# Parts of the merged activations made during the last merge panels, and decay rates made at the third merge tile

**Profiler page.** The page is one execution under the profiler, slowest core; times in us unless marked ns, Lnnn a source line. Parts: engine busy times, 40 slices in busy tenths (PEclk is TensorE's granted clock), DMA queues, the critical chain, the costliest instruction groups (busy, mean ns, idle before and its releaser), DMA issues.

```text
span 3494.1 us, 38094 instructions
## 1 busy us (share of the span) xinstructions
PE 2382.4 (68%) x14750; PEld 2035.6 (58%) x14750; DVE 2875.2 (82%) x3467; ACT 1009.5 (29%) x1529; POOL 1259.2 (36%) x975
## 2 busy tenths in 40 slices
PE   8869999989899999999989899300044430003444
PEld 7859999988788888888989779200011110001111
DVE  7698867867886886887777857899999999998777
ACT  1404433434644544453565545100000000000000
POOL 6351101101110110110000000468866788887663
PEclk7779999989999999999999999655567665556777
DMA  9517968868796996896454245899999999999998
GB/s 362 211 25 284 343 241 297 328 242 286 263 324 242 325 326 240 316 324 210 157 170 133 83 159 188 326 383 427 427 427 427 407 427 425 427 427 427 427 427 346
DMA packets 223692, 1069.00 MB, mean 306 GB/s; under 512 B 24344, under 2 KB 30488, under 8 KB 157592
## 3 DMA queue, kind: packets, MB, share of 16 engines
q0 software_dynamic: 119808, 704.70, 50.6%
q1 hardware_dynamic: 103704, 361.87, 29.0%
HBM read 1062.80 MB, written 3.67 MB: 305 GB/s over the span
## 4 chain that ended last, share of the span: by engine, by line
PE 52%; DVE 18%; POOL 15%; DMA 9%; issue 4%; ACT 2%; DVEq 0%; SPq 0%; ACTq 0%
PE ps L593 52%; POOL wide L1734 6%; DMA wide<-in_up,idx_t 5%; DVE acts L2611 5%; POOL wide_b L1734 4%; POOL raws L1734 3%; DMA wide_b<-in_up,idx_t 2%; DVE wide L2539 1%; POOL a_acc L1734 1%; DMA a_raws<-in_ada 1%; DVE a_raws L2468 1%; DVE a_acc L1774 1%; DMA raws<-in_up,idx_t 1%; DVE a_raws L2465 1%; ACT acts L1274 1%
## 5 line engine op out<-in xcount | busy, mean ns | idle before, releaser
L593 PE MATMUL ps<-opa_both,w_hi 128*128 128x256 f32 (+1 forms) x5024 | 1153.8, 318 | 44.1 <-DVE opa_both L1833 23.9
L1750 DVE TENSOR_TENSOR raws_r<-raws,w_hi 128x1024 fp32r<-128x1024 f32 x607 | 729.2, 1224 | 286.0 <-ACT w_hi L1213 281.8
L593 PEld LDWEIGHTS ps<-opa_both,w_hi 128*128 128x128 f32 x5024 | 832.4, 194 | 107.2 <-issue 41.3
L593 PE MATMUL ps<-opa_both,raws_r 128*128 128x256 f32 x3152 | 883.4, 284 | 0.0
L1213 ACT ACTIVATE w_hi<-raws 128x1024 fp32r<-128x1024 f32 x607 | 637.8, 1057 | 710.8 <-PE ps L593 440.8
L593 PEld LDWEIGHTS ps<-opa_both,raws_r 128*128 128x128 f32 x3152 | 609.5, 193 | 7.4
L1649 POOL DMA_DIRECT2D a_raws<-in_ada x320 | 169.2, 529 | 1183.3 <-DVE a_acc L1774 925.8
L593 PE MATMUL ps<-opb_both,w_hi 128*128 128x512 f32 (+1 forms) x1952 | 578.3, 361 | 4.8 <-DVE opb_both L2434 4.8
L593 PE MATMUL ps<-opb_both,raws_r 128*128 128x256 f32 x1616 | 442.3, 282 | 0.0
L1774 DVE SCALAR_TENSOR_TENSOR a_acc<-a_raws,csil,a_acc 128x1024 f32<-128x1024 f32 x317 | 400.9, 1297 | 15.1 <-DMA a_raws<-in_ada 15.0
L593 PEld LDWEIGHTS ps<-opb_both,w_hi 128*128 128x128 f32 x1952 | 343.4, 190 | 57.2 <-DVE opb_both L2434 5.7
(11 more groups left out here) (438 smaller groups left out, 3411.1 us busy)
## 6 DMA issues: line engine op xcount, KB each, us to landing
raws<-in_w SPq DMA_DIRECT2D x607, 512.0 KB, 4.6
a_raws<-in_ada POOLq DMA_DIRECT2D x320, 512.0 KB, 5.8
a_raws<-in_ada SPq DMA_DIRECT2D x28, 512.0 KB, 8.5
raws<-in_ada SPq DMA_DIRECT2D x24, 512.0 KB, 9.5
acts<-in_ada SPq DMA_DIRECT2D x12, 512.0 KB, 7.8
x_res<-in_xT SPq DMA_DIRECT2D x1, 2048.0 KB, 12.6
out<-x_res SPq DMA_DIRECT2D x2, 1024.0 KB, 24.2
wide<-in_up,idx_t POOLq DMA_INDIRECT x109, 25.9
```

The lines of the kernel that those rows point to most:

```text
L593: return nc.tensor.matmul(out, lhs, rhs, start=start, stop=stop)
L1750: TT(w_lo[p % RAW].rearrange("p b n -> p (b n)"), raw[p % RAW], w_hi[p % HI][:, :, :].rearrange("p b n -> p (b n)").bitcast(F32), ALU.subt ...
```

**Starting point.**

| what | value |
|---|---|
| time, median of 3 runs | 3499.49 us (3492.52 to 3504.14) |
| span of the profiled execution | 3494.1 us |
| busy over the span: PE, DVE, ACT, POOL | 68%, 82%, 29%, 36% |
| mean granted TensorE clock | 0.818 |
| chain that ended last, by engine | PE 52%, DVE 18%, POOL 15%, DMA 9%, issue 4%, ACT 2% |
| last merge product to first output matmul | 753.14 to 762.42 us |

**Task.**

```python
merged = (jax.nn.sigmoid(ga) * (y_ssm @ w_proj_ssm[l])
          + jax.nn.sigmoid(gb) * (y_att @ w_proj_attn[l]))
x = x + g1 * (merged @ w_out[l])
h2 = rms_norm(x, norm_mlp_g[l]) * (1.0 + sc2) + sh2
x = x + g2 * (jnp.square(jax.nn.relu(h2 @ w_ff1[l])) @ w_ff2[l])
...
log_a = -LRU_C * r * jax.nn.softplus(-lam.astype(jnp.float32))   # second block
a = jnp.exp(log_a)
```

**Modification.** ScalarE makes the first three of the four high pieces at merge tile 15, after its second gate; VectorE makes the matching low pieces there. The fourth pieces stay behind the last merged tile. The decay rates move from behind the merge to merge tile 2. TensorE's wait for the last merged tile moves behind the first half panel of the output projection.

```diff
-            wait_freed(pe, GRP["out"] - 1)
+
+            def last_merged(j):
+
+                if j == 0:
+                    wait_freed(pe, GRP["out"] - 1)
+
             linear(PAN["out"], GRP["out"], opa, ready=("op", 16, 4), beat=0, swapped=True, sums=plain_sums(4),
-                   both=opa_both)
+                   between=last_merged, both=opa_both)
...
+            def merged_high(j):
+
+                s = slice(4 * j, 4 * j + 4)
+                wait_freed(act, GRP["merge"] + 4 * j + 3)
+                nc.scalar.activation(opa_hi[:, s, :], tmp[:, s, :], ACT.Copy).then_inc(S["nh"], 1)
+
...
+                if n == 15:
+                    for j in range(3):
+                        merged_high(j)
                 split_to(base + 6 + AHEAD)
-            wait_freed(act, GRP["out"] - 1)
-            for j in range(4):
-                s = slice(4 * j, 4 * j + 4)
-                nc.scalar.activation(opa_hi[:, s, :], tmp[:, s, :], ACT.Copy).then_inc(S["nh"], 1)
+            merged_high(3)
...
-            ops = [8]
-
-            def operand_lo(src):
-
-                for j in range(4):
-                    s = slice(4 * j, 4 * j + 4)
-                    dve.wait_ge(S["nh"], ops[0] + 1)
-                    TT(opa_lo[:, s, :], src[:, s, :], opa_hi[:, s, :].bitcast(F32), ALU.subtract).then_inc(S["op"], 1)
-                    ops[0] += 1
-
+            def merged_low(j):
+
+                s = slice(4 * j, 4 * j + 4)
+                dve.wait_ge(S["nh"], 8 + j + 1)
+                TT(opa_lo[:, s, :], tmp[:, s, :], opa_hi[:, s, :].bitcast(F32), ALU.subtract).then_inc(S["op"], 1)
...
+            def decay_rates():
+
+                room = kcr[:, :, :].rearrange("p a n -> p (a n)")
+                nl, e8, z8, s8, q8 = (room[:, 8 * i:8 * i + 8] for i in range(5))
+                link(TS(nl, col("lru_lam_2", 0, 8), -1.0, None, ALU.mult))
...
+                link(STT(sp4[:, :], nl, 4.0, s8, ALU.mult, ALU.add))
+
             for n in range(16):
                 base = PAN["merge"] + 6 * n
...
                 rest_to(base + 2 + AHEAD)
+                if n == 2:
+                    decay_rates()
                 if n == 3:
                     ada_cols(1)
                 ada_steps(q0, (q0 + q1) // 2)
                 rest_to(base + 4 + AHEAD)
                 ada_steps((q0 + q1) // 2, q1)
+                if n == 15:
+                    for j in range(3):
+                        merged_low(j)
                 rest_to(base + 6 + AHEAD)
...
-            ops[0] = 8
-            room = kcr[:, :, :].rearrange("p a n -> p (a n)")
-            nl, e8, z8, s8, q8 = (room[:, 8 * i:8 * i + 8] for i in range(5))
-            link(TS(nl, col("lru_lam_2", 0, 8), -1.0, None, ALU.mult))
...
-            link(STT(sp4[:, :], nl, 4.0, s8, ALU.mult, ALU.add))
-            operand_lo(tmp)
+            merged_low(3)
```

More of the change, by code:

```diff
@@ L2091, in take_out @@
                 TS(acts[:, h, qs], ps[:, 2 + u % 2, 0:P], 1.0, None, ALU.mult).then_inc(S["ov"], 1)
+            def decay_rates():
+                room = kcr[:, :, :].rearrange("p a n -> p (a n)")
+                nl, e8, z8, s8, q8 = (room[:, 8 * i:8 * i + 8] for i in range(5))
+                link(TS(nl, col("lru_lam_2", 0, 8), -1.0, None, ALU.mult))
+                link(TT(nl, nl, col("lru_lam_2", 0, 8), ALU.min))
+                exp(e8, nl, [vcx[:, 8 * i:8 * i + 8] for i in range(4)])
+                link(TS(z8, e8, 2.0, None, ALU.add))
+                link(V.reciprocal(z8, z8))
+                link(TT(z8, z8, e8, ALU.mult))
+                link(TT(q8, z8, z8, ALU.mult))
+                link(TS(s8, q8, 1.0 / 19, None, ALU.mult))
+                for d in (17, 15, 13, 11, 9, 7, 5, 3):
+                    link(STT(s8, s8, 1.0 / d, q8, ALU.add, ALU.mult))
+                link(TS(s8, s8, 1.0, 8.0, ALU.add, ALU.mult))
+                link(TT(s8, s8, z8, ALU.mult))
+                link(TS(nl, col("lru_lam_2", 0, 8), -1.0, 0.0, ALU.mult, ALU.max))
+                link(STT(sp4[:, :], nl, 4.0, s8, ALU.mult, ALU.add))
             for n in range(16):
```

**Forecast.** TensorE was taken to set the time around the change. Column sums starting 10.1 us earlier, less 0.5 us of starved TensorE at the third tile, save about 9.6 us: 3489.9 us, between 3481.0 and 3498.0.

**Effect.** Change in run time: -0.30%.

| | before | after |
|---|---|---|
| time, median | 3499.02 us (3492.52 to 3504.14) | 3487.64 us (3481.67 to 3494.31) |
| ratio, 95% interval | | 0.9970 (0.9961 to 0.9979) |
| profiled execution: time, span | span 3494.1 us | 3484.82 us, span 3482.6 us |
| PE, DVE, ACT, POOL busy | 68%, 82%, 29%, 36% | 68%, 83%, 29%, 36% |
| mean granted TensorE clock | 0.818 | 0.818 |

The kernel is faster by 0.3% (0.21 to 0.39%), 7 to 14 us. The time before was measured again beside the new kernel, in more executions, hence the slightly other median than in the first table.

What follows compares the result with a forecast made beforehand.

Steps and rivals of the forecast that it cites:

- the idle time as a whole: Between the last merge matmul and the first output matmul: TensorE idles 9.32 us before the change.
- The clock: First half panel of the output projection: 4.77 us at clock 0.50 before, 2.8 us at the higher clock after.
- the wait behind the half panel: TensorE ends the half panel at 755.9 us, then waits for the last merged tile until 757.0 us.
- take their 11 us and end at the lower clock as before: Column sums behind the half panel: start 10.1 us earlier, unchanged in length and final clock; the shift lasts to the end.
- The third tile: Third merge tile: the 7.0 us of decay rates barely fit into three panels of lead; 0.5 us of starved TensorE allowed.
- The rival: Decay rates and three low pieces starve TensorE, giving back 10.7 us; lower clock costs 2 us per place: 3504 us; no own chance.

**Why the prediction was right, and where its size was off.**

The forecast was 3489.9 us, 9.6 us faster; measured were 3487.64 us, 11.4 us faster by the medians and 10.5 us (7 to 14) by the ratio. Direction and mechanism held; two terms of the sum were off. The interval of the measured gain is 7 us wide, so the times confirm the sum only roughly, and the terms are read from traces.

**Main cause.** Before, TensorE idled 9.3 us between the last matmul of the merge and the first of the output projection, since VectorE finished the last merged tile, then made the decay rates (7.0 us) and then the first low piece (1.2 us) of the merged activations, which the projection takes in high and low parts, in four pieces. ScalarE had all four high pieces by 757.9 us and delayed nothing. After, the first three pieces exist when the merge ends, and TensorE goes straight on: 0.12 us between the two matmuls. The column sums, 64 one-column matmuls for the modulation behind the projection's first half panel (eight pairs of matmuls over merged tiles 0 to 7), start 10.83 us earlier, and by the norm behind the projection the gain is 12.4 us. It lasts to the end (span 11.5 us shorter).

**Which part of the change does it.** The early pieces. With them alone and the decay rates left behind the merge the kernel was as fast as with the whole change: ratio 0.9956 (0.9941 to 0.9972) against 0.9955 (0.9937 to 0.9973), side by side. The 7.0 us of decay rates then run beside 10 to 11.5 us of column sums on TensorE. With the decay rates moved alone TensorE still idled 4.11 us, and the column sums came 4.7 us sooner behind the last merge matmul, where the whole change made it 10.8 us and the early pieces alone 11.1 us (each from one trace; a second one gave 9.1 and 11.05 us). The times alone do not part the two: in the set of executions that had both, the decay rates moved alone gave 0.9977 (0.9964 to 0.9990) and the early pieces alone 0.9983 (0.9973 to 0.9993). It is the traces that do. The prediction took the idle time as a whole and didn't part them.

**The clock.** The prediction put 2.0 us of the gain to the first half panel, 4.77 us at the clock of 0.50 before, 2.8 us at 1.00 after. That held: it ran at 1.00. The cause is shown by the kernel before with its gap filled by unused matmuls: the half panel took 2.86 us there, with the same chain on VectorE. The Trainium skill, page "TensorE: Matmul & The Clock Gate", Part 1, says that a gate halves the array's clock after idleness and lets it run in full after activity; these runs agree, with 0.50 after 9.32 and 4.11 us of idling and 1.00 with the gap filled. The column sums do not fit that statement: there the clock fell to 0.50 with PE busy throughout in the profile (8.10 of 8.10 us in the kernel before), and the measurement decides.

**The step that was mis-sized: the wait behind the half panel.** The prediction had the last merged tile at 757.0 us, by adding VectorE's single durations, and a wait of 1.1 us (755.9 to 757.0). The tile came at 756.3 us: the chain began at 749.42 and not 749.6 us, and instructions in a row overlap by some 0.08 us (the third piece ends at 752.91, the first split starts at 752.83). Three low pieces took 3.49 us and not 3.7, two weight splits 2.35 and not 2.4, the products and sums 1.20 and not 1.3. The wait was 0.45 us, so the sums start 10.83 us earlier and not 10.1. It is no constant: in a second trace of the whole change it was 2.19 us. With the wait put back ahead of the half panel TensorE idled 3.08 us there, so placing it behind hides part of it, 2.7 us against the first trace and 0.95 us against the second. The column sums are its first user: they write the PSUM buffer in which the last product of the merge lay.

**The step that came out otherwise: the column sums "take their 11 us and end at the lower clock as before".** They ended at 0.50, but took 10.5 us up to the next panel and not 10.9, which makes the lead 11.25 us, and the clock came back 3.3 us behind them and not 5.5 us. There a pair of matmuls takes 0.64 instead of 0.35 us; once both kernels are at 1.00 again, the lead is 12.4 us. These 1.6 us are not shown to belong to the change: the stretch from the sums to the norm took 109.2 us before and 107.6 us after, but 110.8 us in the second trace of the same changed kernel. What differs is how long the clock stays at 1.00 before it falls, and so the sums took between 9.96 and 13.27 us behind the half panel from one trace to another.

**The third tile.** For the decay rates, moved to the third merge tile, 0.5 us of starved TensorE were predicted. The wait was 0.19 us, and by the sums at that tile (515 us) the lead with which this execution came in had shrunk by 0.4 us. In the four traces with the rates at the third tile (two of them of the whole change) the wait was 0.19, 0.67, 0.79 and 0.47 us, and none in the traces without: small, but a loss, for a move that the pieces made needless.

**The rival** (the rates and the pieces starve TensorE, slower) didn't come: the three panels that the weight splits run ahead of TensorE covered nearly all of the 7.0 us at the third tile, and the 3.49 us of pieces at tile 15 only moved the last merged tile, which the half panel covers but for 0.45 us (2.19 us in the second trace).

**What to carry to other kernels.**

When one stage ends on a result that only the tail of the next one needs, make the operand of the ready part ahead of the end, and place the wait where the missing part, or the buffer that it frees, is first used. Before moving a second chain out of the way, look whether the first move already puts it beside other work: here the 7.0 us of decay rates fit beside the column sums, and moving them only cost 0.2 to 0.8 us. With times that scatter by 10 us, measure the stretch around the change in the traces, end it where the edit ends (here the same work behind it varied by 3 us), and compare two variants side by side.

**What the hardware showed.**

- 64 matmuls of one column each keep PE busy in the profile, yet the granted clock falls to 0.50 during them in every trace, and the wide matmuls behind them still run at 0.50 for 3.3 to 5.5 us (the kernel after, the kernel before). Sums of the same form, during the merge at about 512 us, took from 8.84 to 11.31 us from one run to another.
- How long the clock stays at 1.00 in these sums behind the half panel varied: in one trace of the changed kernel it fell within 1 us and they took 13.27 us; in one with the pieces early and the decay rates left behind it fell after some 4.3 us and they took 9.96 us.
- An idle time of 3.08 us left the clock at 1.00, and one of 4.11 us was followed by a whole half panel at 0.50 (5.25 us instead of 2.9). Each is one trace.
